# Cached pages laid two rows to a partition, the two pages of a block on even and odd partitions

## The edit

A page is read as 64 pairs of adjacent rows, 4 KB each, and a pair goes to one partition. The even page of a block of two is written to the even partitions and the odd page to the odd ones, so both fill a slot of 1024 columns for one kind. There are as many transfers as before, and each is still 256 KB. Slot (u) now holds the rows of parity u of both pages, and the key view, the value view and the table of near distances follow that order; a softmax and a sum over keys don't depend on the order. The table for the last page now lies on every second column of the last two slots, and is written after the far bias instead of beside it.

```diff
--- before.py
+++ after.py
@@ -85,10 +85,11 @@
     c = np.zeros((P, C_ALL), np.float32)
     c[:, C_ID:C_ID + P] = np.eye(P)
     rows = np.arange(P)
+    last = [PAST - PAGE + 32 * j + 2 * i + u for j in range(QUADS) for u in range(2) for i in range(16)]
     for part in range(P):
         t, b = divmod(part, BUCKETS)
         c[part, C_TM:C_TM + P] = rows % T == t
-        hot = [bucket(PAST)] + [bucket(PAST + t - k) for k in range(PAST - PAGE, PAST)]
+        hot = [bucket(PAST)] + [bucket(PAST + t - k) for k in last]
         hot += [bucket(t - k % T) for k in range(NEW)]
         c[part, C_HOT:C_HOT + 161] = np.array(hot) == b
     row, quad = 8 * (rows // 32) + rows % 8, rows // 8 % QUADS
@@ -214,7 +215,7 @@
         knat_s = wbuf[0:NEW, 1, 3072:4096].rearrange("p (k n) -> p k n", n=WID)
 
         keys = arena_k[:, :].rearrange("p (g n) -> p g n", g=NPG)
-        kblocks = arena_k[:, :].rearrange("p (g k c i) -> p g k c i", g=NPG, k=2, i=32)
+        kblocks = arena_k[:, :].rearrange("p (n k u c i) -> p n k u c i", n=NBLK, k=2, u=2, i=32)
         mT = arena_k[:, 0:DT * TOK].rearrange("p (m t) -> p m t", t=TOK)
         ext = arena_k[:, 2304:2304 + 8 * EXT].rearrange("p (m t) -> p m t", t=EXT)
         cvs = arena_k[:, 4784:4784 + 8 * 306].rearrange("p (s m t) -> p s m t", s=2, t=306)
@@ -340,8 +341,21 @@
         w_up_v = a["w_up"][0].rearrange("(k p) (h n) -> p k h n", p=P, h=2)
         w_down_v = a["w_down"][0].rearrange("(k p) n -> p k n", p=P)
 
-        def kpage(g, kind):
-            return keys[:, g, kind * WID:kind * WID + WID]
+        def kslot(g, kind):
+            at = 2048 * (g // 2) + 1024 * kind + WID * (g % 2)
+            return arena_k[:, at:at + WID]
+
+        def held(page):
+
+            return slice(page % 2, P, 2)
+
+        def kpair(page, kind):
+            at = 2048 * (page // 2) + 1024 * kind
+            return arena_k[held(page), at:at + 1024]
+
+        def vpair(page, kind):
+            at = 4096 * kind + 1024 * (page // 2)
+            return arena_v[held(page), at:at + 1024]
 
         def slot8(s):
             return wbuf[:, s, :].rearrange("p (k n) -> p k n", k=8)
@@ -440,7 +454,7 @@
             g = gdram[:, :, :]
 
             def page(name, pg):
-                return a[name][0].rearrange("g p h n -> g p (h n)")[bass.ds(pg, 1)].rearrange("o p n -> (o p) n")
+                return a[name][0].rearrange("g (p u) h n -> g p (u h n)", u=2)[bass.ds(pg, 1)].rearrange("o p n -> (o p) n")
 
             def page_ids(b):
                 return [sp.value_load(pages[0:1, b * NPG + g:b * NPG + g + 1], min_val=0, max_val=NPHYS - 1)
@@ -449,13 +463,14 @@
             def load_k(b, half, ids):
                 if b >= 1:
                     sp.wait_ge((half_scored, scored)[half], b)
-                for g in range(4 * half, 4 * half + 4):
+                for n in range(2 * half, 2 * half + 2):
                     for kind, name in enumerate(("cache_moba_k", "cache_diff_k")):
-                        sp.dma_start(kpage(g, kind), page(name, ids[g])).then_inc(k_in[g], 16)
+                        for g in (2 * n, 2 * n + 1):
+                            sp.dma_start(kpair(g, kind), page(name, ids[g])).then_inc(k_in[2 * n + kind], 16)
 
             def v_page(b, kind, g):
 
-                return kpage(g, kind) if b == LAST else vals[:, kind, g, :]
+                return kpair(g, kind) if b == LAST else vpair(g, kind)
 
             def v_pages(b, kind, pages, ids):
                 name = ("cache_moba_v", "cache_diff_v")[kind]
@@ -772,7 +787,7 @@
                         for q in range(4):
                             c0 = ZK * kind + 2 * ZH * q + 32 * m
                             last = mm(ps[32 * q:32 * q + 32, 0, at:at + P], Z[:, c0:c0 + 32],
-                                      kblocks[:, 4 * half:4 * half + 4, kind, 4 * q + m, :], start=(m == 0), stop=(m == 3))
+                                      kblocks[:, 2 * half:2 * half + 2, kind, :, 4 * q + m, :], start=(m == 0), stop=(m == 3))
                 last.then_inc((half_scored, scored)[half], 1)
 
             def s_stats(b):
@@ -806,7 +821,7 @@
                 for g in range(4 * half, 4 * half + 4, 2):
                     for par in range(2):
                         for kind in range(2):
-                            v = kpage(g + par, kind) if b == LAST else vals[:, kind, g + par, :]
+                            v = kslot(g + par, kind) if b == LAST else vals[:, kind, g + par, :]
                             last = mm(o(kind, par), PT[:, e, kind, g + par, :], v,
                                       start=(g == 0), stop=(par == 1 and g == NPG - 2))
                 if half == 0:
@@ -1276,18 +1291,21 @@
                 dve.wait_ge(set_pe, 3)
                 b6 = ps[:, 6, :].rearrange("p (k n) -> p k n", k=2)
                 v.tensor_copy(ownb[:], b6[:, :, 129:161]).then_inc(set_up, 1)
-                near = bias_s[:, :, NPG - 1, :]
-                own(v.tensor_scalar(near, b6[:, :, 1:33], con[:, C_JQ:C_JQ + 1], None, ALU.mult))
+                own(v.tensor_copy(far, b6[:, :, 0]))
+                own(v.tensor_copy(bias_s[:, :, :, :], far.unsqueeze(2).unsqueeze(3).broadcast_to([P, 2, NPG, 32])))
+                near = bias_s[:, :, NPG - 2:NPG, :].rearrange("p k u (i e) -> p k u i e", e=2)[:, :, :, :, 1]
+
+                def hot_rows(j):
+                    return b6[:, :, 1 + 32 * j:33 + 32 * j].rearrange("p k (u i) -> p k u i", u=2)
+
+                own(v.tensor_scalar(near, hot_rows(0), con[:, C_JQ:C_JQ + 1], None, ALU.mult))
                 for j in range(1, QUADS):
-                    near_j = v.scalar_tensor_tensor(out=near, in0=b6[:, :, 1 + 32 * j:33 + 32 * j],
+                    near_j = v.scalar_tensor_tensor(out=near, in0=hot_rows(j),
                                                     scalar=con[:, C_JQ + j:C_JQ + j + 1], in1=near,
                                                     op0=ALU.mult, op1=ALU.add)
                     if j < QUADS - 1:
                         own(near_j)
                 near_j.then_inc(set_up, 1)
-                own(v.tensor_copy(far, b6[:, :, 0]))
-                v.tensor_copy(bias_s[:, :, 0:NPG - 1, :],
-                              far.unsqueeze(2).unsqueeze(3).broadcast_to([P, 2, NPG - 1, 32])).then_inc(set_up, 1)
 
             def lambdas():
                 dve.wait_ge(lam_exped, 1)
```

## What the kernel has to compute

```python
def diff_sample(q, k_new, v_new, pool_k, pool_v, page_table, bias_t, lam):
    DB, T = q.shape[:2]
    P = page_table.shape[1] * PAGE_SIZE
    kp = pool_k[page_table].reshape(DB, P, N_HEADS_B, 2, HEAD_DIM)
    vp = pool_v[page_table].reshape(DB, P, N_HEADS_B, 2 * HEAD_DIM)
    k_all = jnp.concatenate([kp, k_new], axis=1)
    v_all = jnp.concatenate([vp, v_new], axis=1)
    return diff_attend(q, k_all, v_all, P + jnp.arange(T), jnp.arange(P + T), bias_t, lam)

# MoBA: the same pages in blocks of 256 rows (two pages); of the 4 blocks each query keeps
# the 3 whose mean key scores highest, and attends to them and to the new rows
    kfull = pool_k[page_table[:, :nbp * ppb]].reshape(DB, nbp, MOBA_BLOCK, H, Dh)
    kmean = jnp.pad(kfull.astype(F32).mean(2).transpose(0, 2, 1, 3), ...)
    idx, valid = moba_select(qh, kmean, nbp)
    d_sel = q_pos[None, None, :, None, None] - k_pos_sel
    s_sel = jnp.einsum('bhqd,bhqnkd->bhqnk', qh, k_sel).astype(F32) * scale + bias_t[hi, t5_bucket(d_sel)]
```

## The kernel as it stood

| | before |
|---|---|
| time, median of 3 executions | 616.01 us (614.54 to 618.94) |
| span of the profiled execution | 616.7 us |
| mean granted TensorE clock | 0.978 |
| TensorE matmul busy | 567.1 us, 92% of the span |
| VectorE busy | 393.9 us, 64% |
| ScalarE busy | 245.4 us, 40% |
| GpSimd busy | 62.1 us, 10% |
| DMA | 142.06 MB in 107833 packets, mean 230 GB/s |
| SyncE's and ScalarE's queues (q1, q10) | 40.4% and 25.5% of 16 engines' span |

### Its profile

How to read it: one execution, slowest core, us unless ns; L and a number is a source line. 1 busy time by engine, 2 the same in 40 slices (tenths; PEclk the granted TensorE clock), 3 DMA queues, 4 the chain that set the end, 5 groups by cost and what they waited for, 6 DMA issues and landing times.

```text
span 616.7 us, 11654 instructions
## 1 busy us (share of the span) xinstructions
PE 567.1 (92%) x4426; PEld 483.2 (78%) x4426; DVE 393.9 (64%) x822; ACT 245.4 (40%) x537; POOL 62.1 (10%) x160
## 2 busy tenths in 40 slices
PE   5899989899999989879998997999999999799993
PEld 3899988676575665647576775999999999799993
DVE  4752476478686696866547435478788888744433
ACT  5553242433042131330440032475677666634321
POOL 1000002612112111210100000011111111100000
PEclk9999999899999999998999998899999999899997
DMA  8579994889999999999733564044565445273502
GB/s 291 149 254 376 372 303 144 290 284 345 379 380 384 379 383 381 379 385 348 274 102 137 192 217 137 1 137 136 173 202 170 136 145 171 62 231 123 183 1 77
DMA packets 107833, 142.06 MB, mean 230 GB/s; under 512 B 13181, under 2 KB 70665, under 8 KB 107788
## 3 DMA queue, kind: packets, MB, share of 16 engines
q1 hardware_dynamic: 58044, 87.22, 40.4%
q10 hardware_dynamic: 48976, 51.91, 25.5%
q0 software_dynamic: 768, 2.36, 1.2%
HBM read 137.50 MB, written 6.32 MB: 233 GB/s over the span
## 4 chain that ended last, share of the span: by engine, by line
PE 65%; DMA 11%; SPq 9%; DVE 7%; issue 3%; ACT 3%; DVEq 0%
PE ps L599 14%; PE ps L635 8%; PE ps L637 8%; PE ps L636 8%; DMA wbuf<-in_w_in 7%; SPq L463 5%; PE ps L943 4%; PE ps L945 4%; PE ps L944 4%; PE ps L774 3%; DMA arena_k<-in_cache_diff_k 3%; SPq L454 3%; PE ps L810 2%; SPq L446 2%; DVE arena_k L1303 2%
## 5 line engine op out<-in xcount | busy, mean ns | idle before, releaser
L635 PE MATMUL ps<-xhi,whi 128*128 128x288 f32 x328 | 97.2, 296 | 0.0
L636 PE MATMUL ps<-xlo,whi 128*128 128x288 f32 x328 | 96.9, 295 | 0.0
L637 PE MATMUL ps<-xhi,wlo 128*128 128x288 f32 x328 | 96.5, 294 | 0.0
L1303 DVE STREAM_TRANSPOSE arena_k<-arena_k 128x1024 f32<-128x1024 f32 x64 | 75.9, 1221 | 16.1 <-DMA arena_k<-in_cache_diff_k 16.1
L599 PE MATMUL ps<-hT,wbuf 128*128 128x288 f32 x256 | 67.9, 420 | 0.0
L637 PEld LDWEIGHTS ps<-xhi,wlo 128*128 128x128 f32 x328 | 61.8, 189 | 0.0
L636 PEld LDWEIGHTS ps<-xlo,whi 128*128 128x128 f32 x328 | 61.6, 188 | 0.0
L635 PEld LDWEIGHTS ps<-xhi,whi 128*128 128x128 f32 x328 | 61.5, 188 | 0.0
L599 PEld LDWEIGHTS ps<-hT,wbuf 128*128 128x128 f32 x256 | 48.9, 196 | 14.1 <-issue 1.8
L943 PE MATMUL ps<-fhi,dhi 128*128 128x288 f32 x176 | 53.3, 303 | 3.9 <-issue 3.9
L635 PE MATMUL ps<-xhi,phi 128*128 128x288 f32 x168 | 50.2, 299 | 2.9 <-DVE plo L1308 2.7
(11 more groups left out here) (246 smaller groups left out, 1130.1 us busy)
## 6 DMA issues: line engine op xcount, KB each, us to landing
arena_k<-in_cache_moba_k SPq DMA_DIRECT2D x64, 256.0 KB, 7.1
arena_k<-in_cache_diff_k SPq DMA_DIRECT2D x64, 256.0 KB, 9.0
wbuf<-in_w_up ACTq DMA_DIRECT2D x16, 1024.0 KB, 6.5
arena_v<-in_cache_moba_v SPq DMA_DIRECT2D x56, 256.0 KB, 8.4
arena_v<-in_cache_diff_v SPq DMA_DIRECT2D x56, 256.0 KB, 10.5
wbuf<-in_w_down ACTq DMA_DIRECT2D x8, 1408.0 KB, 6.3
wbuf<-in_w_in ACTq DMA_DIRECT2D x8, 1024.0 KB, 13.8
wbuf<-in_w_gate ACTq DMA_DIRECT2D x8, 1024.0 KB, 13.1
```

Of the source, the lines that this page charges most:

```text
L635: mm(ps[:, q, 0:TOK], high[:, k, :], xhi[:, k, :], start=(k == 0), stop=False)
L636: mm(ps[:, q, 0:TOK], high[:, k, :], xlo[:, k, :], start=False, stop=False)
L637: last = mm(ps[:, q, 0:TOK], low[:, k, :], xhi[:, k, :], start=False, stop=(k == DT - 1))
L1303: v.transpose(keys[:, g, :], keys[:, g, :]).then_inc(k_turned, 1)
```

## Measured

Run time went up by 1.7%.

| | before | after |
|---|---|---|
| time, median | 617.48 us (614.54 to 621.52) | 628.19 us (626.32 to 629.33) |
| ratio, 95% interval | | 1.0173 (1.0123 to 1.0223) |
| span of the profiled execution | 616.7 us | 627.4 us |
| DMA packets | 107833 | 91449 |
| DMA, mean over the span | 230 GB/s | 226 GB/s |

The changed kernel is 1.7% slower, 10.7 us. It moves the same 142.06 MB in 16384 packets fewer (107833 less 91449, 64 for each of the 256 page transfers).

The account below looks back on a forecast made before the run. Transfers were taken to bound the kernel from about 160 to 285 us; 1.6 us less for each of five to six sequences makes 8 to 9.5 us, 7 to 8 kept, bias table under 1 us: 608.5 us, range 601 to 632.

Parts of the forecast that it names:

- 4 KB packets move the pages at about 412 GB/s instead of 381: Bound stretch: a sequence's pages take 20.4 us instead of 22.0 us; 8 to 9.5 us in all, 7 to 8 kept.
- bytes, order and number of transfers stay: Page transfers: the change leaves these, transposes and matmuls as they are, and only halves the page packets, 2 to 4 KB each.
- the change acts from 160 to 285 us: From about 160 to 285 us transfers bind the kernel, at 381 GB/s; five to six of eight sequences are loaded there.
- The strongest way to slower: Page writes to every second partition: engines may meet, rate 10% lower, 2.4 us per sequence; slower by over 1%: chance 0.31.
- the bias table's new order costs under 1 us: Bias table, far from the bound stretch: its reordering is a few small VectorE operations, under 1 us.

## Afterwards

### Why the prediction was wrong

The prediction was 608.5 us, 7 to 8 us less than before; the kernel took 628.19 us, 10.7 us more than the 617.48 us measured beside it. The main cause: writing a page to 64 partitions instead of 128 raised the cost of its issue on SyncE from 333 and 382 ns to 475 and 546 ns, and so made SyncE the limit of the stage of the sequences. With the 4 KB runs kept and only 4 of the 32 issues moved to ScalarE's queue for six of the eight sequences, the kernel fell to 618.01 us. The second cause: 4 KB page packets beside 1 KB weight packets held up the input projection; with the first sequence alone back in 2 KB runs the kernel took 622.27 us.

By the profiles, one execution of each kernel, the 10.7 us add up as 6.8 + 11.3 - 9.1 + 1.7. The first key scores came 6.8 us late. From there to the last value matmul it took 194.4 us, against 183.1 us with the issues shared: 11.3 us for the dear issue. Those 183.1 us stand against 192.2 us before: 9.1 us gained by the 4 KB packets. The last 1.7 us went at a lower TensorE clock in the output projections, and nothing ties them to the change.

- That 4 KB packets move the pages at about 412 GB/s instead of 381, worth 8 to 9.5 us in the stage of the sequences, of which 7 to 8 us would be kept: right in mechanism and near in size, but not reached by the changed kernel. With 4 of 32 issues on another queue the rate was 398 GB/s, the gate weights' 1 KB packets among them, and from first key scores to last value matmul it took 183.1 us against 192.2 us, 9.1 us less.
- That bytes, order and number of transfers stay, and that the issues therefore add nothing: this step failed. The number of issues stayed, their cost did not. Where nothing held it up, SyncE issued a page every 0.65 us (four pages of keys from 196.24 to 198.83 us) instead of every 0.50 us (206.67 to 208.66 us). It also reads eight page numbers between two sequences, 4.6 us in both kernels, in which it issues nothing. As an estimate it needs 32 x 0.65 + 4.6 = 25.4 us for a sequence instead of 32 x 0.50 + 4.6 = 20.6 us. Before, the transfers held SyncE back, and a sequence took 24.7 us from one round of issues to the next; the prediction wanted to be faster than that, and SyncE alone is slower. In the changed kernel a round took 26.6 us, with 4 of the 32 issues on ScalarE's queue 23.7 us. Waits for a free buffer are not the cause: from 140 to 290 us SyncE had one, of 3.0 us. With the partition map alone, in 2 KB runs, the kernel took 627.26 us at 344 GB/s. With the old layout and an issue padded to 0.7 us it took 633.13 us; padded to 0.6 us, which is 23.8 us a sequence, 618.71 us. The cost is a threshold, crossed where SyncE's time for a sequence exceeds that of its transfers.
- That the change acts from 160 to 285 us: this step failed too. It left out the stage in which the first sequence's pages are loaded beside the input weights. The two queues moved the same number of packets, 548 and 549 in 6 us, so page packets of 4 KB in place of 2 KB cut the weights from 0.79 to 0.55 MB; a piece of weights took 24.2 us instead of 16.7 us, and the first key scores came 6.8 us later: 3.8 us of it TensorE stood idle longer, and most of the rest it ran at the lower clock that followed (0.50 from 80 to 85 us, 1.00 before). The Trainium skill, "DMA: Bandwidth & Descriptors", section on queues, rings and completion order, states that an engine takes turns between its queues packet by packet; the trace agrees, by these counts. With the first sequence alone in 2 KB packets the scores were back at 111.8 us.
- The strongest way to slower was given as 631 us, through engines that meet on the same partitions. The time was near by luck, the mechanism wrong: in a program of transfers alone, with 512 KB behind each issue, every second partition took 401 GB/s. Only pages written to one half of the partitions each were slow, at 234 GB/s there, and at 245 GB/s and 722.11 us in the whole kernel. The Trainium skill, "SBUF — State Buffer", section on the DMA port swizzle, has one half of the partitions reach half of the ports; the traces agree in direction, at 234 to 245 GB/s. Every second partition has no such loss, at 401 GB/s.
- That the bias table's new order costs under 1 us: nothing contradicts it. With the first sequence in 2 KB runs, that order in place, the first scores begin 0.2 us later than before.
- Why an issue on 64 partitions is dearer than on 128 stays open. On every second partition, on one half and on every fourth it cost the same 0.54 to 0.55 us in the program of transfers alone, and with 2 KB runs on 64 partitions 0.55 us, so it is neither the stride nor the length of the run.

### What to carry to other kernels

Before a transfer is reshaped, compare two times for one round of the loop: what the issuing queue needs, all its issues and whatever else it does in between (here the reads of page numbers, 4.6 of 25.4 us), and what the bytes need on the DMA engines. The shape must leave the first clearly the smaller, else the transfers lose their backlog. Where it doesn't, moving an eighth of the issues to another queue can be worth 10 us (628.19 to 618.01 us).

When two queues have work, longer packets on one take bytes from the other. Make them long only where nothing urgent with short packets runs beside them, and load late what is needed late: moving 4 MB of values behind the input weights gained 0.6% by itself. With the first sequence in 2 KB runs, its values moved behind the input weights and an eighth of the later issues on ScalarE's queue, the 4 KB runs pay: 607.75 us against 617.73 us. The old layout with the values moved and the issues shared in the same way took 615.47 us.

### What the runs showed of the hardware

- The issue of 256 KB of a page on SyncE cost 333 to 382 ns on 128 partitions and 475 to 552 ns on 64 or 32; 512 KB on 64 partitions in 4 KB runs cost 605 ns (medians).
- SyncE issued nothing for 4.6 us while it read eight page numbers into registers.
- Two hardware queues with work share the DMA engines by packets, not bytes: 782 to 778 with 2 KB and 1 KB packets, 548 to 549 with 4 KB and 1 KB.
- Transfers that write 64 alternate partitions ran at 401 GB/s (512 KB each), those that write 64 adjacent ones, lower and upper half in turn, at 234 GB/s (256 KB each), with the same 4 KB runs.
- A stretch in which TensorE was busy 1.73 of 5 us was followed by 5 us at a granted clock of 0.50, in which it did 23 matmuls instead of 40.
- Two idle semaphore increments a page on SyncE led to one issue every 0.60 us instead of 0.50 and cost nothing measurable (ratio 1.0022); four cost 2.5%.
